# Ranks of the steps in the statically planned DeltaNet stage of a hybrid decoder layer, shifted by kind

**Profile.** One profiled execution on the slowest core, in us unless ns is written; L12 is line 12 of the kernel. 1 busy time (PEld: TensorE's weight loads), 2 busy tenths in 40 slices (PEclk: granted clock), 3 DMA queues, 4 the chain that ended last, 5 costly groups with the idle time before them and its releaser, 6 DMA issues.

```text
span 1822.8 us, 28176 instructions; the slowest of 8 cores (1813.0 to 1822.8 us)
## 1 busy us (share of the span) xinstructions
PE 1603.5 (88%) x10263; PEld 918.5 (50%) x10396; DVE 1372.4 (75%) x2558; ACT 1285.5 (71%) x2358; POOL 380.0 (21%) x507
## 2 busy tenths in 40 slices
PE   3788898889898988988989888888979999999998
PEld 2566676776677667333432222222435555555554
DVE  3897989899898977233468888887568777777775
ACT  4888888898998976555679899997344444444443
POOL 2543434344443552100030000020011000000000
PEclk9799989999998988989989999999999999999999
DMA  9610110202010050433290000020899422262211
GB/s 224 106 41 23 49 59 1 70 9 74 1 47 24 1 85 10 90 87 87 54 158 1 1 1 1 36 24 23 213 247 186 135 70 70 71 148 67 80 70 58
DMA packets 68493, 127.72 MB, mean 70 GB/s; under 512 B 27368, under 2 KB 39656, under 8 KB 66308
## 3 DMA queue, kind: packets, MB, share of 16 engines
q1 hardware_dynamic: 43412, 86.55, 15.6%
q0 software_dynamic: 24944, 39.37, 12.8%
HBM read 110.68 MB, written 34.60 MB: 80 GB/s over the span
## 4 chain that ended last, share of the span: by engine, by line
PE 41%; DVE 28%; ACT 17%; DMA 6%; issue 5%; POOL 2%; SPq 1%; DVEq 0%; ACTq 0%; POOLq 0%
PE upps L72 12%; PE downps L72 8%; DVE acc L84 7%; PE coreps L72 6%; ACT PT L107 6%; DVE uacc L84 4%; PE dfps L72 3%; PE pO L72 3%; PE slot L72 3%; DVE MR L80 3%; ACT L107 2%; PE projps L72 2%; PE dfv L72 2%; DVE PaO L80 2%; DVE acc L88 2%
## 5 line engine op out<-in xcount | busy, mean ns | idle before, releaser
L107 ACT ACTIVATE uacc<-upps,pp_s 128x384 f32<-128x384 f32 (+1 forms) x264 | 164.2, 635 | 236.8 <-PE upps L72 198.0
L84 DVE SCALAR_TENSOR_TENSOR uacc<-upps,pp_s,uacc 128x384 f32<-128x384 f32 (+1 forms) x528 | 271.1, 570 | 19.5 <-ACT uacc L107 19.5
L107 ACT ACTIVATE PT<-slot 128x1024 bf16<-128x1024 f32 (+1 forms) x320 | 277.5, 997 | 10.5 <-PE slot L72 10.2
L84 DVE SCALAR_TENSOR_TENSOR acc<-stg,pp_s,acc 128x512 f32<-128x512 f32 x240 | 210.9, 891 | 0.8
L72 PE MATMUL pO<-PT,Vd 128*128 128x512 bf16 (+3 forms) x613 | 180.1, 373 | 27.7 <-DVE raw L92 17.5
L72 PE MATMUL coreps<-MR,L 128*128 128x256 f32 (+3 forms) x896 | 157.6, 302 | 39.7 <-DVE MR L80 7.9
L72 PE MATMUL projps<-xnT,wbuf 128*128 128x512 bf16 x731 | 183.0, 392 | 7.4 <-ACT rsb L107 2.5
L80 DVE TENSOR_TENSOR PaO<-PaO,PT 128x1024 bf16<-128x1024 bf16 (+3 forms) x240 | 164.2, 684 | 17.9 <-ACT PT L107 12.4
L107 ACT ACTIVATE MR<-coreps 128x256 fp32r<-128x256 f32 (+1 forms) x320 | 131.0, 438 | 38.6 <-PE coreps L72 19.5
L72 PE MATMUL downps<-Wd,act 128*128 128x512 bf16 x682 | 153.7, 384 | 4.9 <-DVE act L80 3.5
L72 PE MATMUL upps<-hnT,wup 128*128 128x386 bf16 (+2 forms) x1056 | 156.0, 309 | 1.5 <-DVE uacc L84 1.5
(11 more groups left out here) (236 smaller groups left out, 2903.4 us busy)
## 6 DMA issues: line engine op xcount, KB each, us to landing
out<-ht SPq DMA_DIRECT2D x48, 512.0 KB, 4.6
ht<-out SPq DMA_DIRECT2D x32, 512.0 KB, 3.6
xt<-xl SPq DMA_DIRECT2D x24, 512.0 KB, 4.2
xs<-xnT SPq DMA_DIRECT2D x8, 1024.0 KB, 4.1
wbuf<-w_in POOLq DMA_DIRECT2D x56, 128.0 KB, 6.5
xr<-xl SPq DMA_DIRECT2D x13, 512.0 KB, 5.6
Wd<-w_down POOLq DMA_DIRECT2D x22, 256.0 KB, 14.1
wup<-w_up POOLq DMA_DIRECT2D x16, 352.0 KB, 35.0
```

The costliest lines, as they stand in the source:

```text
L84: return self.on(self.engine.scalar_tensor_tensor(*a, **k), last)
L107: return self.on(self.engine.activation(*a, **k), last)
```

**Old kernel.**

- time, median of 3 (lowest to highest): 1821.91 us (1821.43 to 1823.02)
- the profiled execution's own time: 1824.64 us
- span of its slowest core (all cores): 1822.8 us (1813.0 to 1822.8)
- busy: TensorE / VectorE / ScalarE / GpSimd: 88% / 75% / 71% / 21% of the span
- first projection of the attention stage begins: about 734 us into the span

**Computes.**

```python
BATCH = 4; SEQ = 4096; D_MODEL = 1024; DN_HEADS = 4; DN_CONV = 4   # head size 128
...
proj = rms_norm(h, norm1_w[l]) @ w_in[l]
dq, dk, dv, dz, da, db, fq, fk, fv = jnp.split(proj, IN_SPLITS, axis=-1)
qkv = jax.nn.silu(causal_dwconv(jnp.concatenate([dq, dk, dv], axis=-1), dn_conv_w[l]))
cq, ck, cv = jnp.split(qkv, (DN_QK, 2 * DN_QK), axis=-1)
q_a = l2_norm(cq.reshape(B_, S_, DN_HEADS, DN_HEAD_K))
k_a = l2_norm(ck.reshape(B_, S_, DN_HEADS, DN_HEAD_K))
v_a = cv.reshape(B_, S_, DN_HEADS, DN_HEAD_V)
...
o_a = gated_delta_rule(q_a, k_a, v_a, g_a, beta_a).astype(h.dtype)   # a triangular solve in each chunk, a scan over chunks
o_a = rms_norm(o_a, dn_norm_w[l]) * jax.nn.silu(dz.reshape(B_, S_, DN_HEADS, DN_HEAD_V))
```

**Modification.** Every step kind gets its own constant added to its rank (kinds that are not listed get 0). The steps of the column chains (`CHAIN`) moreover get a new base rank: within a tile it ran from -4.7 with a width of 3.0, counted from 4 times the tile's number; now it runs from -3.86 with a width of 3.40 in even tiles, and from -3.40 with a width of 3.36 in own tiles. `hold` goes from 400.0 to 464.6 ns. The steps, their durations in the plan, their dependences and the buffers stay.

```diff
-    plan = Plan({"proj": 2, "core": 6}, 400.0)
+    plan = Plan({"proj": 2, "core": 6}, 464.6)
...
+    SHIFT = {"o2": 0.1, "ho_": 0.29, "q": 0.08, "O": -0.61, "hrx": -0.48, "si": 0.72, "hxT": -0.41, "hqs": -0.08, "hE": -0.18, "hzs": 0.34, "hol": 0.04, "hcb": -0.41, "hq2": -1.06, "hor": 0.45, "rz": 0.24, "hi": 0.44, "ge1": -0.05, "mu": 0.05, "hca": -0.79, "hmu": 0.05, "hon": 0.09, "tc": 0.39, "R0": 0.21, "hsi": -0.09, "pj": -0.21, "sx": -0.1, "E2": -0.24, "me": 0.19, "hrz": -0.09, "hin": -0.07, "qd": 0.41, "fr": 0.15, "sq": 1.06, "E1": 1.08, "xs": 0.03, "hnm": -0.5, "gsp": -1.17, "hmix": -0.93, "xl": 0.34, "xrs": -0.09, "ma": -0.6, "hxa": -0.74, "nm": -0.49, "hxn": -0.32, "hxc": 0.03, "vt": 0.19, "mb": 0.17, "ho": 0.02, "xnT": -0.1, "ho2": 0.34, "zs": -0.16, "hr": -0.07, "r2": 0.02, "in": 0.04, "eb": 0.39, "hpj": 0.02, "rx": -0.58, "g": 0.27, "gb": -0.92, "lb": 0.22, "vn": -0.28, "gbl": -0.64, "L0": -0.16, "hc": -0.05, "S": -0.15, "on": -0.17, "sy": -0.62}
+    SPREAD = {0: (-3.86, 3.40), 1: (-3.40, 3.36)}
+    CHAIN = ("pj", "hi", "st", "ho", "t0", "t1", "t2", "t3", "si", "vT", "vt", "q2", "nm", "ln", "rx", "mu", "zs")
+
     def rank_of(key, rank):
-        return rank
+
+        if key[0] in CHAIN:
+            tt, cc = key[1:]
+            part = tile_chains(tt).index(cc) / len(tile_chains(tt))
+            first, width = SPREAD[tt % 2]
+            rank += first + width * part - (3.0 * part - 4.7)
+        return rank + SHIFT.get(key[0], 0.0)
 
     for key, (engine, ns, rank, after, held, table, late) in list(plan.steps.items()):
         ns, late = SPEED.get(kind_of(key), (ns, late))
```

**After the run.** Change in run time: -0.73%.

The kernel takes 1809.66 us (median; 1808.99 to 1814.8) after the change, against 1821.91 us before: a ratio of 0.9927 with a 95% interval of 0.9913 to 0.9941, or 12.25 us less. The profiled execution's slowest core (now core 5) spans 1808.0 us, against 1822.8.

The account below looks back on a forecast made before the run. No single engine was taken to bound the DeltaNet stage, VectorE being nearest. Idle time saved, 14 us in the middle, 5 in the tail and 1 at the beginning, made 20 us, for 1802 us (range 1784 to 1823).

Parts of the forecast that it names:

- VectorE is nearest to a bound and the rest is handoffs: DeltaNet stage, 100 to 640 us: VectorE busy 496.8 of 540 us, waiting on short handoffs of the triangular inverse from TensorE.
- The tail gets denser, 5 us: DeltaNet stage, 660 to 734 us: column work left as filling saves 5 us, about a fifth of VectorE's 25 us idle.
- A third of the middle's 43 us of idle, 14 us: DeltaNet stage, 100 to 640 us: a third of VectorE's 43 us of idle time goes, saving 14 us.
- 1 us in the beginning: Start of the DeltaNet stage, where VectorE idles 4 of 42 us and loads still arrive: 1 us saved.
- A longer hold merges table loads, perhaps ten: ScalarE in the DeltaNet stage: 87 table loads take 111.6 us; ten fewer would give ScalarE about 13 us.
- The change removes no arithmetic: DeltaNet stage: arithmetic stays the same; only idle time and table loads can be removed.
- The later stages keep their work, and the gain arrives in full: Stages after DeltaNet: their work is unchanged, so the full 20 us gain should arrive at the end.
- The other side: chains ranked later come too late: Seven later tile borders: blocks wait for the last key chain, 2 us each, about 1836 us; slower by over 0.2%: 0.16.

**Why the prediction was right in its direction and range, and where its sum failed.**

Forecast were 1802 us (1784 to 1823), 20 us less than before; measured were 1809.66, 12.25 less.

The main cause of the measured gain is the order which the whole change gives, and it shows as idle time of VectorE, the engine nearest to a bound: on the mean of the eight cores 91.6 us instead of 101.7 up to the first attention projection, 10.1 us less. Another 3.2 us come from VectorE's instructions taking 623.8 us instead of 627.0; what shortened them was not tested. Attention thus starts 13.3 us earlier. This is an account and not a proof that VectorE is what held the stage: idle and busy time of any engine sum to the stage's length, and TensorE's idle time fell too, from 111.1 to 99.0 us.

No part gives the whole gain by itself. The later chains alone gave a ratio of 1.001, the hold alone 1.0029, the constants and the hold without the later chains 1.0001, and the whole change without the hold 0.999. With each kind's rank moved by a mere 0.01 the whole change kept about half, 0.9961. One part may give some of it by itself: with the constants alone the cores' spans averaged 5.5 us less than before (1812.7 against 1818.2), but from few executions, and with the longer hold added none was left (1.0001). So it is the combination that carries the gain.

Point by point:

- *VectorE is nearest to a bound and the rest is handoffs.* Not tested as such. VectorE still has the most busy time of the stretch from 100 to 640 us after the change, but on the core read there TensorE is close, 495.1 us of 540 against 498.8.
- *The tail gets denser, 5 us.* Near in size: behind the last column projection VectorE idled 23.7 us before and 19.0 after. Of the mechanism one half held: blocks ran ahead, and four of them were left at that point instead of six (seen on one core). The tail did not get denser, though, but shorter: VectorE was busy for 69% of it before and 66% after. And a shorter tail, 77 us cut to 56, is no gain by itself: with the later chains alone it was as short, with 20.1 us of idle, and the last column projection came 26.6 us later, so that the time stayed the same (1.001). That the size came out near is partly luck.
- *A third of the middle's 43 us of idle, 14 us.* This is the term that failed. The middle gave 6.1 us: 43.9 us of idle became 37.8, by core 33.0 to 42.5. Nothing in the rows said that the middle could be filled by a third; the share was assumed. How much hangs on the order is seen with the same later chains, the same constants, the same hold and the same number of table loads, but every kind's rank moved by 0.01: there the middle idled 48.5 us, 10.7 more than after the change, though in a trace from another occasion, and the kernel before took 7 us more there.
- *1 us in the beginning.* It gave nothing: 34.1 us of idle in the first 100 us before, 34.8 after.
- *A longer hold merges table loads, perhaps ten.* Four went, 87 to 83, and not by the hold alone: with the constants and the old hold there were 81. They don't explain the gain: with the ranks moved by 0.01 there were 83 as well and half of the gain, and the hold alone had 85 and was slower.
- *The change removes no arithmetic.* So it is, and the sum had no term for it; yet VectorE's work took 3.2 us less.
- *The later stages keep their work, and the gain arrives in full.* Attention began 13.3 us earlier on the mean of the cores, and the time fell by 12.25. The profiled spans differ by more, 17.9 us on the mean (1817.9 to 1800.0), because the stages behind took 1084.6 us instead of 1089.1. The six other orders that were tried took 1087.0 to 1089.5 us there, so these 4.5 us are not shown to belong to the change; and the profiled execution of before took 1824.64 us, 2.7 more than the median.
- *The other side: chains ranked later come too late.* By themselves the later chains lost what they won in the tail, but the 14 us of waits feared at the tile borders do not show: in traces from two occasions, VectorE idled 5.5 us more than before ahead of the last column projection, 3.7 of it in the first 100 us, and its work took 3.2 us more.

What stays open: which steps of the middle make this order better than the one with the ranks moved by 0.01. On one core, in the middle, VectorE waited there 14.7 us for TensorE in the rounds of the triangular inverse (`MR`), against 7.8 after the change, and 5.7 against 0.4 for the columns that ScalarE stages, but only 1.9 against 7.6 before the state updates and 6.1 against 10.3 before the copies of `L`. So the short handoffs are spread otherwise, and no single wait holds the difference.

**What to carry to other kernels.**

With a static order over several coupled engines, judge a change of ranks by the idle time of the engine nearest to its bound over the whole stage, read on all cores and cut at an event such as the last feeder step, and not by how one stretch shrinks: work moved across the cut lengthens the other side. Before a gain is put down to the idea behind the ranks, break the ties otherwise and run that too; here one draw of nudges of 0.01 took back half of it, and a part that looks independent changed sign in company: the longer hold cost time alone and was needed beside the rest. An offline model with calibrated durations can propose orders, but it could not rank them within 1%: it promised 3.6 us where none came (constants and hold without the later chains) and a loss of 7.2 us where there was a gain (ranks moved by 0.01).

**What the runs showed of the hardware that was not expected.**

In this kernel a switch of ScalarE's function table cost only the load. From the timeline of core 1 after the change (start, duration):

```profile
299.74 0.62 ACT L107 ACTIVATE silb<-acc 128x512 bf16<-128x512 f32 x1
300.38 1.28 ACT L107 ACT_TABLE_LOAD   x1
301.68 1.14 ACT L107 ACTIVATE E<-coreps,sc 128x128 f32<-128x128 f32 x4
...
305.85 1.28 ACT L107 ACT_TABLE_LOAD   x1
307.14 0.63 ACT L107 ACTIVATE silb<-acc 128x512 bf16<-128x512 f32 x1
```

The next activation starts 1.30 and 1.29 us after the load did, and the one before ends 0.02 us ahead of it, so hardly more than the 1.28 us is lost. It is the same, 1.29 or 1.30 us, at 82 of this core's 83 loads in the first 740 us; behind the other, the first of the program, ScalarE waits for a transfer. The Trainium skill, "ScalarE: Activation LUTs", section "What ACT_TABLE_LOAD costs", has the same 1283 ns for the load, and adds a drain of about 1380 ns to every switch, 2.66 us in all; no such drain shows in these lines, and the measurement decides for this kernel.

The work of VectorE itself varied by 9 us between orders of the same instructions: on the mean of the cores 621.2 us with the constants and the hold but without the later chains, 630.2 with the later chains alone. The convolution taps vary, too. In the first 735 us of core 1 the mean of one is 885 ns before, 872 after and 901 with the constants by kind alone (groups of 240: busy us, mean ns, idle before).

```profile
L84 DVE SCALAR_TENSOR_TENSOR acc<-stg,pp_s,acc 128x512 f32<-128x512 f32 x240 | 209.6, 885 | 0.8
```

```profile
L84 DVE SCALAR_TENSOR_TENSOR acc<-stg,pp_s,acc 128x512 f32<-128x512 f32 x240 | 208.2, 872 | 1.5
```

```profile
L84 DVE SCALAR_TENSOR_TENSOR acc<-stg,pp_s,acc 128x512 f32<-128x512 f32 x240 | 214.0, 901 | 0.9
```

But these taps don't tell the sum: where they are longest, with the constants alone, VectorE's work on that core is less than before (622.8 us against 626.9). The first tap of each chain, a TENSOR_SCALAR, goes the other way there: 568 ns on the mean of 80, against 667 before and 623 after. What makes an instruction longer in one order than in another was not measured.
